# Hybrid attention block on eight cores: small tiles moved so that weight slots, tokens and the shared SBUF space start on multiples of 2048 bytes

### What is the reference?

```python
hn = rmsnorm(h, norm_mix); proj = hn @ w_in
gq, gk, gv, gg, ga, sq, sk, sv, gate_a, gate_b = split(proj)
y_gla = gla_branch(gq, gk, gv, gg, ga) @ w_branch_gla   # 4 heads, chunks of 64, decaying state
y_swa = swa_branch(sq, sk, sv) @ w_branch_swa           # 16 heads on 4 kv heads, window 128
merged = sigmoid(gate_a) * y_gla + sigmoid(gate_b) * y_swa
h = h + merged @ w_out
h = h + square(relu(rmsnorm(h, norm_mlp) @ w_up)) @ w_down
```

### Which lines change?

Instructions, their order and their waits are the same on every engine. What changes is where tiles lie. Eight tiles of the low part (k_end0, ones and the six softmax columns, 1920 bytes with what they round to) are declared first, so that w_raw starts at 18,432 = 9 x 2048. Eleven small ones (cols, neg_sink, eps, rs_col, rs_half, decay0, ss_qk, o_ss, o_rs, h_ss, h_rs) go behind all the regions, to 227,328 and up. What remains between has sizes that are multiples of 2048.

```diff
+        k_end0 = sb("k_end0", [P, GLA_HEADS, CHUNK])
+        ones = sb("ones", [P, P])
+        mx = sb("mx", [P, SWA_HEADS])
+        m_neg = sb("m_neg", [P, SWA_HEADS])
+        s_gap = sb("s_gap", [P, SWA_HEADS])
+        s_exp = sb("s_exp", [P, SWA_HEADS])
+        den = sb("den", [P, SWA_HEADS])
+        den_inv = sb("den_inv", [P, SWA_HEADS])
         w_raw = sb("w_raw", [P, RAWS, PIECE])
...
-        cols = sb("cols", [P, C_ALL])
-        sink = cols[:, C_SINK:C_SINK + SWA_HEADS]
-        neg_sink = sb("neg_sink", [P, SWA_HEADS])
-        ones = sb("ones", [P, P])
-        eps = sb("eps", [P, 1])
...
         k_dec = sb("k_dec", [P, GLA_HEADS, P])
-        k_end0 = sb("k_end0", [P, GLA_HEADS, CHUNK])
-        decay0 = sb("decay0", [P, GLA_HEADS])
         kv_tok = sb("kv_tok", [P, 2, 2 * KV_HEADS * HD])
         q_tok = sb("q_tok", [P, SWA_HEADS * HD])
-        ss_qk = sb("ss_qk", [P, SWA_HEADS + 2 * KV_HEADS])
...
+        with ExitStack() as region:
+            sb("hold_all", [P, a_floats + c_floats + RAWS_MORE * PIECE], F32, region)
+            cols = sb("cols", [P, C_ALL], F32, region)
+            neg_sink = sb("neg_sink", [P, SWA_HEADS], F32, region)
...
+            h_rs = sb("h_rs", [P, 1], F32, region)
+        sink = cols[:, C_SINK:C_SINK + SWA_HEADS]
```

More of the change, by code:

```diff
@@ L229, in program @@
         causal = const[:, N_CAUSAL:N_CAUSAL + P].bitcast(I32)
-        cols = sb("cols", [P, C_ALL])
-        sink = cols[:, C_SINK:C_SINK + SWA_HEADS]
-        neg_sink = sb("neg_sink", [P, SWA_HEADS])
-        ones = sb("ones", [P, P])
-        eps = sb("eps", [P, 1])
-        rs_col = sb("rs_col", [P, 2])
-        rs_half = sb("rs_half", [P, 1])
         q_dec = sb("q_dec", [P, GLA_HEADS, P])
         k_dec = sb("k_dec", [P, GLA_HEADS, P])
-        k_end0 = sb("k_end0", [P, GLA_HEADS, CHUNK])
-        decay0 = sb("decay0", [P, GLA_HEADS])
         kv_tok = sb("kv_tok", [P, 2, 2 * KV_HEADS * HD])
         q_tok = sb("q_tok", [P, SWA_HEADS * HD])
-        ss_qk = sb("ss_qk", [P, SWA_HEADS + 2 * KV_HEADS])
[L244 to L253, removed]
         a_floats, c_floats = 2 * KB * SEQ, 3 * GLA_HEADS * P
@@ L329, in program @@
             w_more = sb("w_more", [P, RAWS_MORE, PIECE], F32, region)
+        with ExitStack() as region:
+            sb("hold_all", [P, a_floats + c_floats + RAWS_MORE * PIECE], F32, region)
+            cols = sb("cols", [P, C_ALL], F32, region)
+            neg_sink = sb("neg_sink", [P, SWA_HEADS], F32, region)
+            eps = sb("eps", [P, 1], F32, region)
+            rs_col = sb("rs_col", [P, 2], F32, region)
+            rs_half = sb("rs_half", [P, 1], F32, region)
+            decay0 = sb("decay0", [P, GLA_HEADS], F32, region)
+            ss_qk = sb("ss_qk", [P, SWA_HEADS + 2 * KV_HEADS], F32, region)
+            o_ss = sb("o_ss", [P, GLA_HEADS], F32, region)
+            o_rs = sb("o_rs", [P, GLA_HEADS], F32, region)
+            h_ss = sb("h_ss", [P, 2], F32, region)
+            h_rs = sb("h_rs", [P, 1], F32, region)
+        sink = cols[:, C_SINK:C_SINK + SWA_HEADS]
         ps = ctx.enter_context(nc.psum_tensor("ps", [P, 8, HALF], F32))
```

### What did one profiled run look like?

One profiled execution on the slowest core, in us unless ns is written; L12 is line 12 of the kernel. 1 busy time (PEld: TensorE's weight loads), 2 busy tenths in 40 slices (PEclk: granted clock), 3 DMA queues, 4 the chain that ended last, 5 costly groups with the idle time before them and its releaser, 6 DMA issues.

```text
span 345.9 us, 4440 instructions; the slowest of 8 cores (344.9 to 345.9 us)
## 1 busy us (share of the span) xinstructions
PE 339.4 (98%) x1624; PEld 271.5 (78%) x1624; DVE 279.2 (81%) x337; ACT 247.4 (72%) x335; POOL 1.0 (0%) x7
## 2 busy tenths in 40 slices
PE   8799999999999999999999999999999999999996
PEld 6477788888888888888887578687788788888886
DVE  3689699868986575557589975989999989998894
ACT  4886779757974464533959688877889888788870
POOL 0000000000000000000000000000000000000000
PEclk9999999999999999999999999999999999999999
DMA  7999344350898866669729999999999999999701
GB/s 184 297 296 259 127 121 125 121 163 13 265 315 270 242 192 143 206 191 288 209 72 297 312 335 333 339 323 331 316 343 300 338 334 331 321 322 324 260 2 61
DMA packets 23781, 83.21 MB, mean 241 GB/s; under 512 B 2768, under 2 KB 3152, under 8 KB 23760
## 3 DMA queue, kind: packets, MB, share of 16 engines
q1 hardware_dynamic: 22896, 81.47, 75.4%
q10 hardware_dynamic: 864, 1.46, 1.3%
HBM read 82.40 MB, written 0.52 MB: 240 GB/s over the span
## 4 chain that ended last, share of the span: by engine, by line
PE 89%; DMA 5%; DVE 4%; SPq 1%; ACT 1%; issue 0%
PE ps L1033 27%; PE ps L1035 26%; PE ps L1034 26%; DMA w_raw<-wt 3%; DMA w_raw<-xt 3%; DVE w_lo L748 2%; PE ps L1312 1%; PE ps L1302 1%; PE ps L1335 1%; PE ps L1179 1%; PE ps L1283 1%; PE ps L1280 1%; PE ps L1136 1%; PE ps L1271 1%; PE ps L1072 0%; DVE merged L986 0%
## 5 line engine op out<-in xcount | busy, mean ns | idle before, releaser
L748 DVE TENSOR_TENSOR w_lo<-w_raw,w_hi 128x1024 fp32r<-128x1024 f32 (+1 forms) x63 | 73.7, 1207 | 7.0 <-ACT w_hi L510 7.0
L510 ACT ACTIVATE w_hi<-w_raw 128x1024 fp32r<-128x1024 f32 (+1 forms) x63 | 64.7, 1044 | 17.0 <-PE ps L1035 16.8
L510 ACT ACTIVATE w_hi<-w_more 128x1024 fp32r<-128x1024 f32 x41 | 43.1, 1060 | 8.0 <-PE ps L1035 7.8
L748 DVE TENSOR_TENSOR w_lo<-w_more,w_hi 128x1024 fp32r<-128x1024 f32 x41 | 48.4, 1218 | 0.1
L748 DVE TENSOR_TENSOR w_lo<-w_gt,w_hi 128x1024 fp32r<-128x1024 f32 x32 | 37.9, 1218 | 2.5 <-ACT w_hi L510 2.5
L1033 PE MATMUL ps<-w_hi,xo_hi 128*128 128x512 f32 x96 | 38.8, 404 | 0.0
L510 ACT ACTIVATE w_hi<-w_gt 128x1024 fp32r<-128x1024 f32 x32 | 33.4, 1059 | 6.1 <-PE ps L1035 6.0
L1034 PE MATMUL ps<-w_lo,xo_hi 128*128 128x512 f32 x96 | 37.6, 392 | 0.0
L1035 PE MATMUL ps<-w_hi,xo_lo 128*128 128x512 f32 x96 | 37.6, 392 | 0.0
L1033 PE MATMUL ps<-w_hi,act_u_hi 128*128 128x512 f32 (+1 forms) x68 | 26.1, 383 | 0.0
L1033 PE MATMUL ps<-w_hi,act_h_hi 128*128 128x512 f32 x64 | 26.0, 406 | 0.0
(11 more groups left out here) (225 smaller groups left out, 691.2 us busy)
## 6 DMA issues: line engine op xcount, KB each, us to landing
w_raw<-wt SPq DMA_DIRECT2D x57, 512.0 KB, 6.8
w_more<-wt SPq DMA_DIRECT2D x41, 512.0 KB, 17.9
w_gt<-wt SPq DMA_DIRECT2D x32, 512.0 KB, 15.9
w_gates<-wt SPq DMA_DIRECT2D x9, 512.0 KB, 4.7
w_raw<-xt SPq DMA_DIRECT2D x8, 512.0 KB, 8.9
w_raw<-xh SPq DMA_DIRECT2D x6, 448.0 KB, 6.6
w_gates<-xh SPq DMA_DIRECT2D x2, 448.0 KB, 8.3
w_raw<-wt SPq DMA_DIRECT2D x2, 256.0 KB, 7.3
```

The costliest lines, as they stand in the source:

```text
L510: a.activation(w_hi[:, m % SLOTS, 0:size], raw_piece(n, size), ACT.Copy).then_inc(hi_done, 1)
L748: v.tensor_tensor(w_lo[:, s, 0:size], raw_piece(w_at(m), size), w_hi[:, s, 0:size].bitcast(F32), ALU.subtract).then_inc(lo_done, 1)
```

### How long did it take before?

| | before |
|---|---|
| median of 3 runs | 348.01 us (347.68 to 349.15) |
| the profiled execution | 347.75 us |
| its span, slowest core | 345.9 us (cores 344.9 to 345.9) |
| PE busy | 339.4 us, 98% |
| DVE busy | 279.2 us, 81% |
| ACT busy | 247.4 us, 72% |
| read from HBM | 82.40 MB, 240 GB/s over the span |

### Did it help?

Change in run time: -0.76%.

| | before | after |
|---|---|---|
| median (lowest) of 6 runs each, us | 348.68 (347.68) | 346.00 (345.34) |
| profiled execution, us | 347.75 | 345.37 |
| its span, us | 345.9 | 343.6 |
| steady steps of the K stage, ns from start to start | 233.2 | 227.0 |
| the same of the G stage, ns | 233.3 | 227.3 |

The ratio is 0.9924, 95% interval 0.99 to 0.9948: 1.8 to 3.5 us faster, 2.65 in the middle. One of the six runs after took 384.84 us with the four cores of one die at a granted clock of 0.84 to 0.92; the ratio leaves it out. Forecast were 3.2 us and 344.8 us. The whole interval lies beyond the 1.7 us that the prediction took as the least to be told from no change, and the range holds the time.

What follows compares the result with a forecast made beforehand. TensorE, busy 98% of the span, was taken to bound the kernel through its matmul start distances. Savings of 0.8 + 1.1 + 0.2 + 1.0 + 0.1 = 3.2 us gave 344.8 us on the median's footing, range 341.0 to 349.2 us.

Steps and rivals of the forecast that it cites:

- xo matmuls: 288 matmuls, weights moving and xo stationary: no change; bounds minus 0.5 us if transients vanish, plus 1.9 us at slow pace.
- What bounds it: Whole kernel: TensorE busy 98% of the span; after 24 us, time is matmul count times start-to-start distance.
- K and G: Stages with tokens or kend moving: steps fall to xo's settled 226.7 ns, saving 0.8 us and 1.1 us.
- State matmuls: V steps, 96 matmuls of width 256, gt stationary: 117.5 ns towards 113.3, at most 0.4 us, taken as 0.2.
- Act tiles: Branch, O, U and D matmuls with act tiles stationary: 516 x 2.2 ns = 1.1 us, taken as 1.0.
- The reason given: Matmuls after 24 us: fastest pace, 226.7 ns, comes when both operands start on multiples of 128 bytes.
- Nothing changes: Rival 1, whole kernel: pace belongs to the pair of operands or region, not the start address; 348.0 us, chance 0.26.
- The larger multiple: Rival 2, all matmuls after 24 us: a larger multiple than 128 matters too, 336 us; chance 0.11.
- Slower by equal phase: Rival 3, xo, act and xg/w pairs: equal starts make accesses meet, 233.4 ns for all, 351.5 us; chance 0.09.
- Faster transfers: Rival 4, first 20 us paced by tokens: aligned rows save at most 1.2 us more, 343.6 us; chance 0.10 with forecast.
- The rule on 16 bytes: Rule against the change: engine access granule is 16 bytes, so every tile was aligned before; sum 0, 348.0 us.
- The stream of weights: End of kernel: last weight piece lies ready about 8.7 us, so a PE 3.2 us earlier does not reach it.

Runs made afterwards that it cites:

- first small kernel: Kernel of its own without the layer: one stationary tile, moving tiles at 0, 32, ... 480 bytes past a multiple of 512; settled 226.7 ns at 0, width 512.

### Why was the prediction right, and where it was not?

| step | forecast, us | trace, us |
|---|---|---|
| K stage, to the first matmul with kend | -0.8, and -0.1 for xg stationary and a_low | -0.97 |
| G stage, to the first state matmul | -1.1 | -1.16 |
| state matmuls, V, GG, attention | -0.2 | +0.30 |
| branches, O, up and down | -1.0 | -0.49 |
| xo matmuls | 0 | -0.2, within the stages above |
| sum | -3.2 | -2.3 |

1. **What bounds it**: held. PE's share stayed at 98%, and the time went from the distance of its starts.
2. **K and G**: held. The pace of xo was the right target (227.0 and 227.3 ns). At the end of the last stretch with xg moving the full 1.09 us were gained. Then the step into the last transposes, which wait for t_e, grew from 0.37 to 0.49 us: VectorE took back 0.12 us, where the prediction had counted 0.3. In G, kend's own steps give 168 x 6.0 ns = 1.0 us and xo's transients behind them the rest.
3. **State matmuls: this term has the wrong sign.** The prediction said "against half of 226.7, 113.3. At most 0.4 us". A pace at width 256 is not half of the one at 512: with d of 0 it settles at 120.0 ns (first small kernel). The mean of the passes rose from 115.6 to 119.1 ns; 96 steps by 3.5 ns are 0.34 us. It said that some passes were at the lower value already; four of eight were, at 113.4 ns, and the change took these away and slowed the others (117.8 ns) as well. The 24 matmuls of width 256 with act_u, which the sum left out, went from 117.3 to 119.7 ns, 0.06 us. The wider bounds for this term should have reached above nothing, as no row had width 256 with both tiles on a multiple of 128.
4. **Act tiles: right sign, term over twice too large.** "516 x 2.2 ns" puts the settled 226.7 on every matmul. Measured means after are 228.7 with act_h (229.4 before), 227.2 with act_u (229.0), 230.0 with act_m (229.7), since the stretches start behind a transpose or a stretch of width 256 and settle anew. The 229 of before was itself such a mixed mean; the target was not.
5. **xo**: the settled pace did not change, as said. The transients behind G matmuls are gone, within the bound that the prediction gave for them: the mean went from 229.4 to 228.7 ns, 0.2 us.
6. **The reason given**, a start on multiples of 128, is wrong as a rule. The rows of before could not tell it from the distance modulo 256, and the result neither. It took the kernels shifted as a whole (no loss without any multiple of 128) and the shared space 128 on (slowest with all on multiples of 128). That it gave the right direction is luck: the change that puts every tile on multiples of 128 also brings every distance to 0. Nor did the sum come out term by term. The terms for the state matmuls and for the act tiles were 1.0 us too favourable together, and the timed 2.65 us, with its interval from 1.8 to 3.5, is too coarse to show it; the trace's 2.3 us does.
7. **Rivals.** Nothing changes: fell with the 233.3 to 227.3 ns in K and G. The larger multiple: fell, xo stayed at 226.7 ns settled, and shifts of 64 and 128 cost nothing. Slower by equal phase: fell at width 512, where equal phase is the best there is; at 256 it is what happened, for 0.3 us. Faster transfers: the dense stage starts at 24.63 us, before at 24.60, both medians of the cores. The sign that the prediction gave for this rival, a first matmul before 25.3 us, was met by the letter, 25.16 us after against 25.34 before, but these are starts on two different cores, and they vary by over 1 us from core to core. The Trainium skill, "DMA: Bandwidth & Descriptors", section How a descriptor splits into AXI transactions, has a transfer that starts off a multiple of 256 bytes begin with a transaction at the multiple below it. The prediction's estimate of up to 1.2 us is not seen here; no run took the DMA apart, so such a cost may have been hidden.
8. **The rule on 16 bytes** ("SBUF — State Buffer", the Trainium skill, section Specifications (TRN2)) would have left the sum at 0. The steps at distances of 0, 32, ... 224 bytes, all multiples of 16, differ by up to 7.8 ns (226.7 against 234.5); the measurement decides.
9. **The stream of weights**: not reached. The last piece, in the rows of SP's queue, of ScalarE and of the page's part 6 after (as the earlier trace rows), lies ready for 333.92 - 308.38 - 18.4 = 7.1 us, against 8.7 before:

```profile
308.38 1.39 SPq L488 DMA_DIRECT2D w_more<-wt  x1
```

```profile
333.92 1.06 ACT L512 ACTIVATE w_hi<-w_more 128x1024 fp32r<-128x1024 f32 x1 [0.30 <-PE ps L1037]
```

```profile
w_more<-wt SPq DMA_DIRECT2D x41, 512.0 KB, 18.4
```

### What carries over to other kernels?

Where TensorE bounds a kernel in 4-byte operands, read the distance of matmul starts for each pair of operands in the timeline, and compare the tiles' starts with each other, modulo 256 bytes. Here one pad of 64 bytes gave all of this gain. When a row of the trace lets two readings of an address through, say so and give the chance to the outcome, not to the rule. Carry a pace over only to the same width, and only to stretches long enough to settle. In these kernels a stretch with xo took six to ten steps to settle behind a transpose.

### What was not expected of the hardware?

- For float32r matmuls of width 512 the step depends on the difference of the two operands' starts modulo 256: 226.7 ns at 0 and 252, 229.0 at 64, 233 to 234.5 at other multiples of 32, 236.7 at 4 and 240 bytes. Moving all tiles by 64 or 128 bytes has no effect. Why the difference counts, no run shows, and two pairs of tiles taken in turn do not follow it (231.5 and 233.3 ns).
- A change of the distance between two stretches costs a few slow steps before the pace settles: behind kend, with d going from 192 to 0, six xo steps took 230 ns on average, and with d at 0 throughout none did.
- At width 256 the order is another (113.3 ns at 192, 120.0 at 0), and in the layer kernel a distance of 64 has two paces, 113.4 and 117.8 ns. With gt at a distance of 192 most passes of the layer kernel ran at 117.8 ns too, so the small kernel's 113.3 did not carry over.
- bfloat16 of width 512 steps at 215.8 ns at offsets 0, 64, 128 and 192. So 226.7 ns, float32r's best here, is still 10.9 ns above it.
